# Stick-breaking attention on 8 cores: the halo tokens' scores taken from K as it leaves the projection

**Profiler page.** How to read it: one execution, slowest core, us unless ns; L and a number is a source line. 1 busy time by engine, 2 the same in 40 slices (tenths; PEclk the granted TensorE clock), 3 DMA queues, 4 the chain that set the end, 5 groups by cost and what they waited for, 6 DMA issues and landing times.

```text
span 590.9 us, 11184 instructions; the slowest of 8 cores (581.3 to 590.9 us)
## 1 busy us (share of the span) xinstructions
PE 559.0 (95%) x4164; PEld 529.7 (90%) x4164; DVE 391.7 (66%) x676; ACT 315.8 (53%) x594; POOL 296.5 (50%) x319
## 2 busy tenths in 40 slices
PE   5999699899999999999999999988999999999995
PEld 5999579797989889899998878988999999999994
DVE  2977835678575779766666886765667676664442
ACT  5584554354444546655444764646766766454330
POOL 4634465523151527456463667564987988600000
PEclk7999879899999999999999998999999999999998
DMA  8769934316151524314031323753866757026601
GB/s 233 212 188 267 254 105 117 106 59 157 54 143 55 119 95 105 111 37 108 3 67 41 145 73 108 251 176 91 261 223 216 243 173 260 7 99 196 192 5 72
DMA packets 34741, 80.20 MB, mean 136 GB/s; under 512 B 6528, under 2 KB 15104, under 8 KB 34560
## 3 DMA queue, kind: packets, MB, share of 16 engines
q1 hardware_dynamic: 34688, 79.49, 45.1%
HBM read 68.45 MB, written 1.05 MB: 118 GB/s over the span
## 4 chain that ended last, share of the span: by engine, by line
PE 62%; issue 8%; DVE 7%; DMA 7%; POOL 7%; ACT 6%; SPq 3%; POOLq 0%; DVEq 0%; ACTq 0%
PE proj L212 8%; PE proj L214 8%; PE proj L213 8%; PE turned L213 6%; PE turned L212 6%; PE turned L214 6%; DMA k_t<-k_tmp 3%; PE z L212 3%; PE z L213 3%; PE z L214 3%; SPq L637 3%; PE z L1848 2%; POOL gate L830 2%; PE z L1842 2%; POOL k_tmp L806 2%
## 5 line engine op out<-in xcount | busy, mean ns | idle before, releaser
L953 POOL TENSOR_TENSOR up_lo<-up_raw,up_hi 128x1024 fp32r<-128x1024 f32 x28 | 68.1, 2443 | 20.6 <-ACT up_hi L1222 20.4
L212 PE MATMUL proj<-x_hi,wk_hi 128*128 128x256 f32 x256 | 74.3, 290 | 0.8 <-DVE wk_lo L1307 0.8
L213 PE MATMUL proj<-x_lo,wk_hi 128*128 128x256 f32 x256 | 72.4, 283 | 0.0
L214 PE MATMUL proj<-x_hi,wk_lo 128*128 128x256 f32 x256 | 72.3, 283 | 0.0
L824 POOL COPY carry<-keep 128x2 f32<-128x2 f32 (+1 forms) x56 | 10.4, 186 | 110.4 <-DVE keep L1384 55.6
L212 PE MATMUL proj<-wv_hi,x_hi 128*128 128x512 f32 x128 | 54.2, 423 | 4.6 <-DVE wv_lo L1307 4.6
L214 PE MATMUL proj<-wv_hi,x_lo 128*128 128x512 f32 x128 | 51.7, 404 | 0.0
L213 PE MATMUL proj<-wv_lo,x_hi 128*128 128x512 f32 x128 | 51.4, 401 | 0.0
L212 PEld LDWEIGHTS proj<-x_hi,wk_hi 128*128 128x128 f32 x256 | 48.8, 191 | 1.1 <-DVE wk_lo L1307 0.9
L213 PE MATMUL turned<-g_lo,wd_hi 128*128 128x256 f32 x176 | 49.5, 281 | 0.0
L214 PE MATMUL turned<-g_hi,wd_lo 128*128 128x256 f32 x176 | 49.5, 281 | 0.0
(11 more groups left out here) (314 smaller groups left out, 1923.3 us busy)
## 6 DMA issues: line engine op xcount, KB each, us to landing
up_raw<-in_w_up SPq DMA_DIRECT2D x30, 512.0 KB, 4.6
wd_raw<-in_w_down SPq DMA_DIRECT2D x16, 704.0 KB, 5.8
w_raw<-in_w_first SPq DMA_DIRECT2D x17, 512.0 KB, 7.7
k_t<-k_tmp SPq DMA_DIRECT2D x64, 128.0 KB, 2.4
x_raw<-in_x_tiles SPq DMA_DIRECT2D x28, 256.0 KB, 3.2
x_tok<-in_x_tokens SPq DMA_DIRECT2D x14, 512.0 KB, 3.8
up_raw_more<-in_w_up SPq DMA_DIRECT2D x14, 512.0 KB, 4.8
wo_raw<-in_w_o SPq DMA_DIRECT2D x8, 512.0 KB, 3.9
```

What stands on the lines that cost most here:

```text
L212: pe.matmul(out, sh, mh, start=first and i == 0, stop=False)
L213: pe.matmul(out, sh, ml, start=False, stop=False)
L214: mm = pe.matmul(out, sl, mh, start=False, stop=last and i == n - 1)
L953: pool.tensor_tensor(m["up_lo"][:, i % 4], up_raw(i).rearrange("p (k f) -> p k f", k=KD), m["up_hi"][:, i % 4].bitcast(F32), ALU.subtract) ...
```

**Timings so far.**

| | us |
|---|---|
| median of 3 runs | 592.05 (590.54 to 627.42) |
| span of the profiled execution (slowest core, 5) | 590.9 |
| spans of the 8 cores | 581.3 to 590.9 |
| TensorE busy | 559.0 |
| VectorE busy | 391.7 |

**Task.**

```python
z = jnp.einsum('bhtd,bhsd->bhts', qb, k) * (HEAD_DIM ** -0.5)
mask = (s_idx[None, :] < t_idx[:, None])[None, None]
log_1m = jnp.where(mask, jax.nn.log_sigmoid(-z), 0.0)
tail = lax.cumsum(log_1m, axis=3, reverse=True) - log_1m
att = jnp.where(mask, jnp.exp(jax.nn.log_sigmoid(z) + tail), 0.0)
out = jnp.einsum('bhts,bhsd->bhtd', att, v)
```

**Modification.** The halo unit no longer reads `k_t`. It reads the high and low parts of K where ScalarE and GpSimd leave them, four pairs of heads, three matmuls each: 12 of 32 x 256 in place of 16. `q_halo` has a block for a pair with the two heads' rows in different halves of the partitions, and is filled in four copies from `q_t` before it is moved. The halo scores wait for `k_split` in place of `k_moved`. K has a pair of buffers for each of two jobs (`k_hi0`, `k_lo0`, `k_hi1`, `k_lo1`; the unsplit value lies where the low part will), and `scale_k` waits for the move of two jobs before and for the halo scores of the tile before. For the room the DMA scratch is set to 1024 bytes.

```diff
+DMA_SCRATCH = 1024
-        ("q_halo", [P, 2 * NHB * (HALO_ROWS + NHALO // 2)], F32R),
+        ("q_halo", [P, NHB // 2 * (2 * HALO_ROWS + 2 * NHALO)], F32R),
-        ("k_tmp", [P, 2, 2 * TW], F32),
+        ("k_hi0", [P, 2 * TW], F32R), ("k_lo0", [P, 2 * TW], F32R),
...
+        ("k_hi1", [P, 2 * TW], F32R), ("k_lo1", [P, 2 * TW], F32R),
...
-    t, last = lay(nc, starts(at["keep"], raws)[1], [("k_tmp1", [P, 2, 2 * TW], F32)])
+    for name, start in (("k_raw0", at["k_lo0"]), ("k_raw1", pre["k_lo1"])):
+        t, _ = lay(nc, start, [(name, [P, 2 * TW], F32)])
...
-        def q_halo(h, a):
-            return m["q_halo"][:, (2 * h + a) * HALO_ROWS:(2 * h + a + 1) * HALO_ROWS]
+        def q_halo(j, a):
+            return m["q_halo"][:, (2 * j + a) * HALO_ROWS:(2 * j + a + 1) * HALO_ROWS]
...
             def move_k(J):
...
-                        src = k_parts(e)[odd * HD:(odd + 1) * HD, a].rearrange("p (j t) -> p j t", j=2)
+                        src = k_high_low(e)[a][odd * HD:(odd + 1) * HD].rearrange("p (j t) -> p j t", j=2).bitcast(F32)
...
             def low_k(J):
-                low = k_parts(e)[:, 1]
-                pool.tensor_tensor(low.bitcast(F32R), low, k_parts(e)[:, 0], ALU.subtract).then_inc(k_split, 1)
+                high, low = k_high_low(e)
+                pool.tensor_tensor(low[:], k_raw(e)[:], high[:].bitcast(F32), ALU.subtract).then_inc(k_split, 1)
...
             def high_k(J):
-                act.activation(k_parts(e)[:, 0].bitcast(F32R), k_parts(e)[:, 1], ACT.Copy).then_inc(k_high, 1)
+                act.activation(k_high_low(e)[0][:], k_raw(e)[:], ACT.Copy).then_inc(k_high, 1)
...
             def scale_k(J):
                 if e > 1:
-                    dve.wait_ge(k_moved, 64 * e)
-                dve.tensor_tensor(k_parts(e)[:, 1].rearrange("p (j t) -> p j t", j=2), proj[J % 2][:].rearrange("p (j t) -> p j t", j=2),
+                    dve.wait_ge(k_moved, 64 * (e - 1))
+                    dve.wait_ge(scores_done, FIRST[T + 1] + 1)
+                dve.tensor_tensor(k_raw(e)[:].rearrange("p (j t) -> p j t", j=2), proj[J % 2][:].rearrange("p (j t) -> p j t", j=2),
...
             low_q(0)
             low_q(1)
+            dve.wait_ge(q_halo_zero, 1)
+            dve.wait_ge(q_split, 2)
+            for odd in range(2):
+                rs = slice(odd * HD, (odd + 1) * HD)
+                for a in range(2):
+                    cols = slice(a * HALO_ROWS + odd * NHALO, a * HALO_ROWS + (odd + 1) * NHALO)
+                    dst = m["q_halo"][rs].rearrange("p (j x) -> p j x", j=NHB // 2)[:, :, cols].rearrange("p j (b t) -> p j b t", b=NBLK)
+                    src = m["q_t"][rs].rearrange("p (j o) a (b t) -> p o a j b t", o=2, b=NBLK)[:, odd, a, :, :, 0:HALO]
+                    dve.tensor_copy(dst, src.bitcast(F32)).then_inc(q_halo_ready, 1)
             take("u", 1)
...
             spread_rms(NT - 1)
-            dve.wait_ge(q_halo_zero, 1)
-            dve.wait_ge(q_moved, 32)
-            for a in range(2):
-                dst = m["q_halo"][:].rearrange("p (h x) -> p h x", h=NHB)[:, :, a * HALO_ROWS:a * HALO_ROWS + NHALO].rearrange("p h (b t) -> p h b t", b=NBLK)
-                src = m["q_t"][:, :, a].rearrange("p h (b t) -> p h b t", b=NBLK)[:, :, :, 0:HALO]
-                dve.tensor_copy(dst, src.bitcast(F32)).then_inc(q_halo_ready, 1)
             mark_queries(NT - 1)
...
             def scores(n):
-                pe.wait_ge(k_moved, 64 * (2 * (NT - 1 - T) + 2))
-                if n == 0:
-                    pe.wait_ge(q_moved, 32)
+                if heads:
+                    pe.wait_ge(k_moved, 64 * (2 * (NT - 1 - T) + 2))
+                    if n == 1:
+                        pe.wait_ge(q_moved, 32)
+                else:
+                    pe.wait_ge(k_split, 2 * (NT - T))
...
-                        pe.wait_ge(q_halo_ready, 2)
-                    for h in range(NHB):
-                        for a in range(2):
-                            mm = pe.matmul(zz[0:HALO_ROWS, 0:TW], q_halo(h, a), k_t[T % 2][:, h], start=h == a == 0, stop=h == NHB - 1 and a == 1)
+                        pe.wait_ge(q_halo_ready, 4)
+                    products = []
+                    for j in range(NHB // 2):
+                        high, low = (part[:, j % 2 * TW:(j % 2 + 1) * TW] for part in k_high_low(j // 2))
+                        products.append((q_halo(j, 0), q_halo(j, 1), high, low))
+                    mm = split_products(pe, zz[0:HALO_ROWS, 0:TW], products)
...
-    nc = bacc.Bacc("TRN2", target_bir_lowering=False, num_devices=1)
+    nc = bacc.Bacc("TRN2", target_bir_lowering=False, num_devices=1, dynamic_dma_scratch_size=DMA_SCRATCH)
```

More of the change, by code:

```diff
@@ L266, in memory @@
     attention = [
-        ("q_t", [P, NHB, 2, TOK], F32R), ("q_halo", [P, 2 * NHB * (HALO_ROWS + NHALO // 2)], F32R),
+        ("q_t", [P, NHB, 2, TOK], F32R), ("q_halo", [P, NHB // 2 * (2 * HALO_ROWS + 2 * NHALO)], F32R),
         ("k_t0", [P, NHB, TW], F32R), ("v_t0", [P, BPT, NHB, 2, HD], F32R), ("k_t1", [P, NHB, TW], F32R), ("v_t1", [P, BPT, NHB, 2, HD], F32R),
-        ("k_tmp", [P, 2, 2 * TW], F32),
+        ("k_hi0", [P, 2 * TW], F32R), ("k_lo0", [P, 2 * TW], F32R),
         ("keep", [P, RING, 2, TW + 1], F32), ("gate", [P, RING, 2, TW], F32),
@@ L303, in memory @@
     assert last <= b0
-    t, last = lay(nc, starts(at["keep"], raws)[1], [("k_tmp1", [P, 2, 2 * TW], F32)])
-    m.update(t)
-    assert last <= b0
+    for name, start in (("k_raw0", at["k_lo0"]), ("k_raw1", pre["k_lo1"])):
+        t, _ = lay(nc, start, [(name, [P, 2 * TW], F32)])
+        m.update(t)
     t, _ = lay(nc, at["k_t1"], [("y_hi", [P, KD, TOK], F32R), ("y_lo", [P, KD, TOK], F32R)])
@@ L457, in x_raw, with k_raw, k_high_low @@
             return raw_slot(X, q).rearrange("p (k t) -> p k t", k=KQ)
-        def k_parts(e):
-            return m["k_tmp1"] if e == 1 else m["k_tmp"]
+        def k_raw(e):
+            return m[f"k_raw{e % 2}"]
+        def k_high_low(e):
+            return m[f"k_hi{e % 2}"], m[f"k_lo{e % 2}"]
         def x_squares(X):
```

**Outcome.** The edit saved 1.4% of the run time.

The median is 582.61 us (4 runs), against 591.8 us for the kernel before in the same comparison (4 runs). The ratio is 0.9862, 95% interval 0.9832 to 0.9892: 8.2 us less by the ratio, 6.4 to 10 by its interval, 9.2 us by the medians. Forecast were 9.9 us and 582.1.

What follows compares the result with a forecast made beforehand. PE's (TensorE's) queue was taken as the bound, busy 559.0 of 590.9 us. Matmuls 3.7, waits 4.7 and clock 1.6 sum to 10.0, less 0.1: 592.05 - 9.9 = 582.15, say 582.1 us; own range 579 to 585.5.

Steps and rivals of the forecast that it cites:

- Matmuls, 3.7: Halo scores on PE: four matmuls fewer in each of 8 tiles, 0.47 us a tile, 3.7 us saved.
- Waits, 4.7: PE in front of the halo scores: all waits for K's move go, 4.7 us on core 5.
- clock, 1.6: Behind tile 6's pause on core 5: the low granted clock goes, saving 1.6 us, bounds 0 and 1.6.
- The margin in tile 6: Tile 6's halo scores: the low part of K is ready 2.3 us before PE comes.
- Two K buffers, 0: K's second scaling on DVE: low parts come up to 1.1 us earlier, but PE gains 0.
- Copies, net 0: Four early DVE copies into `q_halo`: cost 0.7 us, taken back at PE; net 0, at most 1.1.
- Scratch, 0: DMA scratch of 1 KB: 0 us, as the old rows show one hardware queue.
- The wait did not come back: Rival, attention tiles: PE stands for something else, only the 3.7 us of matmuls count, 588.3 us; chance 0.17.
- The start did not gain: Rival, kernel start: first head scores come 2.3 us earlier, gain 12.2, time 579.8 us; chance 0.16.
- Two signs of being wrong: Kernel start: first halo score shifted by over 2 us meant wrong; first `wv_lo` split at the same time meant right.
- The transfers were not slower: Rival, weight loads: smaller scratch makes transfers a quarter longer, 14.4 us, time 596.6 us; chance 0.04.
- the 0.1 us taken off: Last part, behind the attention tiles: 0.1 us deducted from the gain for chains there.

Runs made afterwards that it cites:

- experiment 2: Kernel after with the four low by low matmuls added again, 16 per halo unit: 594.99 us, ratio 0.9897 to the kernel before.
- Experiment 1: Kernel after, but the twelve halo matmuls wait for K's move again: 594.47 us, ratio 0.9894 to the kernel before.
- experiment 5: Kernel after with both old waits, halo scores for K's move and K's scaling for all earlier moves: 604.63 us, beside 595.23 for the kernel after.
- experiment 7: Kernel before with only the DMA scratch set to 1024 bytes: 601.96 us, ratio 1.0006 to the kernel before.
- experiment 4: Kernel after, but K's scaling waits for all earlier moves, as with one buffer: 591.82 us, ratio 0.9838 to the kernel before.
- experiment 8: Kernel after with `q_halo` filled in 16 copies in place of 4: 595.25 us, beside 595.23 for the kernel after.
- Experiment 9: Kernel after with `query_at` loaded earlier, `q_t`'s move behind V's weight loads, and ScalarE's norms before V's weights: 595.69 us, against 595.23 for the kernel after.

**Why the prediction was right.**

*Matmuls, 3.7.* Right in size: 0.47 a tile, 3.3 in the stage (experiment 2). They pay in full since PE has no other idle there.

*Waits, 4.7, and clock, 1.6.* Both went, and nothing took their place. The margin in tile 6 was 3.05 us where 2.3 were worked out; the head units never waited for the move. Experiment 1 gives idle back with the wait and experiment 5 the low clock with the longer idle. A term was missing: 0.2 us for each wait, since matmuls don't overlap across it (experiment 1). The intervals show it again: 30.3 us were worked out for tiles 6 to 4 on core 5, and 30.13 to 30.18 were measured. For the stage on core 5, with seven of the eight tiles' matmuls, the prediction comes to 3.3 + 4.7 + 1.6 = 9.6 us; measured were 236.35 - 225.56 = 10.8 (316.20 - 79.85 before, 302.41 - 76.85 after). Five waits at 0.2 are 1.0 of the 1.2 missing. Core 3: 3.3 + 4.1 = 7.4 worked out, 8.1 measured, four waits at 0.2 between. The table's mean of 9.7 is 3.3, the waits of 4.7 (the mean of the eight cores' lists before, of which the earlier trace rows are two), some four and a half of them at 0.2, and 0.8 left for the clock. This term was taken from one core. Five of the eight cores of before have the low clock behind tile 6 (0, 1, 2, 4 and 5, behind 1.98 to 2.43 us of idle, at a cost of 1.4 to 1.8 us each); cores 3, 6 and 7 don't, and core 6 had 2.16 us of idle:

```profile
106.00:108.00 2.00, 2.00 (x17) 1.87 (x15) 1.28 (x4) 0.64 (x2) 0.00 (x1) 1.00 0.87 165
```

In the profile of experiment 7 core 5 kept 1.00 behind 2.50 us of idle. The 1.6 us fit the slowest core of that execution; why the clock fell on some cores and not on others isn't shown.

*Two K buffers, 0.* Right beside the new wait (experiment 4: 0 to 0.2), and for the reason named. It would have been wrong beside the old one (4.7 us between experiments 1 and 5, which ran on different chips). My own expectation of 3 to 5 us of waits in experiment 1 missed that.

*Copies, net 0.* Their sum is 0.53 us, a little below 0.7, the lower end, which I had taken; a fourfold set was still absorbed (experiment 8). None of them was as long as the old 1.28 us one. The Trainium skill, SBUF — State Buffer, section "Who interferes with whom", says that a DVE copy in a two-port mode and a GpSimd instruction exclude each other for the whole instruction. The four copies, 0.13 us apart with no POOL work beside them, agree with it, though no run puts them beside such work.

*Scratch, 0.* Right (experiment 7, 1.0006).

*The rivals.* The wait did not come back. The start did not gain in the mean: it moved from 76.3 to 76.4, since `wv_lo` is split behind the stand for `query_at`. Experiment 9 supports this, as without the stand the first scores came 5.0 us earlier on four cores, but it moved two other things as well. Two signs of being wrong did show on core 5: its first halo scores came 3.0 us earlier, where a shift of over 2 us was named, and its first `wv_lo` split 2.05 us earlier, where the same time was named; the wait for `query_at` grew to 3.70 us and not to some 5. The eight cores tell that this is scatter: their starts move by 2.3 us later to 3.0 us earlier. One core was too little for such a sign. The transfers were not slower (experiment 7).

*To the end.* The last part is 275.2 us before and 275.0 after, so the stage's gain passed through; the 0.1 us taken off was not seen. The profile's mean span fell by 9.9 us, the slowest by 10.5, the timed median by 9.2, and the ratio says 8.2: the forecast of 9.9 lies at the interval's upper end. For single cores the forecast fits less well: core 5 was to come to 580.9 us and has 575.9, most of the difference by its earlier start, and core 3 was to come to 580.9 too and has 578.4. The slowest core after is core 0 with 580.4, which the prediction didn't look at. That the slowest span comes within 0.5 us of the 580.9 is in part luck.

**What to carry to other kernels.**

In a stage where one engine's queue sets the pace, price a pause of TensorE by its idle time, plus 0.2 us of overlap lost, plus the low clock where the traces show it (here 1.4 to 1.8 us on five of eight cores, behind pauses of 1.98 to 2.43 us), and first look whether the waiting instruction can read its operand ahead of a rearrangement, so that the move lands beside work. Two changes that hide the same wait don't add: the second buffer was worth 4.7 us with the old wait and next to nothing with the new one. Cut a span at instructions that both kernels have and compare the parts over all cores, for a single core's span held 3 us of start that came from no edit.

**What the runs showed of the hardware.**

With the waits gone, the cores run alike: the three intervals from tile 6 to tile 3 are 30.13 to 30.19 us on all eight cores and on three chips, where they had been 31.2 to 34.6 on the eight cores of before.

The granted clock can be lower without any pause. The window from 400 to 520 us of core 0, first of the kernel after in the main comparison, then of the same kernel on the third chip:

```profile
400.00:520.00 120.00, 120.00 (x1004) 120.00 (x1003) 80.14 (x166) 76.06 (x124) 89.52 (x38) 1.00 0.58 189
```

```profile
400.00:520.00 120.00, 120.00 (x939) 120.00 (x938) 75.13 (x162) 73.72 (x121) 88.64 (x37) 0.88 0.53 177
```

In windows of 2 us core 0 of the second run has a granted clock of 0.81 in some and of 1.00 in others:

```profile
420.00:422.00 2.00, 2.00 (x17) 2.00 (x16) 1.27 (x4) 0.91 (x1) 1.15 (x2) 0.81 0.72 256
430.00:432.00 2.00, 2.00 (x19) 2.00 (x18) 1.07 (x3) 0.73 (x2) 1.44 (x1) 1.00 0.22 68
```

All eight cores have 1.00 over these 120 us in the first run, 0.88 or 0.89 on cores 0 to 3 and 0.84 on cores 4 to 7 in the second. PE is busy for 120.00 of 120 us in both, but on core 0 1004 matmuls are done in the one and 939 in the other; the last part takes 275.0 us there and 284.4 here in the mean of the cores, with the stage of attention equal to 0.1 us. The kernel before differs in the same way (591.8 and 601.55 us), so the ratios stand; the cause was not looked for.
